# Latent attention: one accumulator for the softmax sums in place of two

**Profile.** One profiled execution on the slowest core, in us unless ns is written; L12 is line 12 of the kernel. 1 busy time (PEld: TensorE's weight loads), 2 busy tenths in 40 slices (PEclk: granted clock), 3 DMA queues, 4 the chain that ended last, 5 costly groups with the idle time before them and its releaser, 6 DMA issues. The chain is left out here.

```text
span 4069.4 us, 57894 instructions
## 1 busy us (share of the span) xinstructions
PE 3482.5 (86%) x23816; PEld 2681.5 (66%) x23816; DVE 1902.2 (47%) x2600; ACT 1308.2 (32%) x2242; POOL 1111.9 (27%) x751
## 2 busy tenths in 40 slices
PE   7999688689679999977999999898579996959891
PEld 6999344578555555456888888775468885747671
DVE  4220544562255666544255311165344454668883
ACT  3111122533323333332154111063223233437761
POOL 0000223210034444411243454300253551122103
PEclk9999588799879999988999999999799998979995
DMA  6451000532482121043232222124564544579985
GB/s 204 151 158 55 35 10 14 206 114 94 122 269 63 48 69 47 13 143 125 75 88 83 84 85 70 42 54 102 175 211 110 133 124 163 202 247 377 383 328 217
DMA packets 359268, 538.78 MB, mean 132 GB/s; under 512 B 61111, under 2 KB 255479, under 8 KB 356569
## 3 DMA queue, kind: packets, MB, share of 16 engines
q1 hardware_dynamic: 340814, 480.02, 37.9%
q10 hardware_dynamic: 10624, 29.37, 2.1%
q0 software_dynamic: 7568, 25.70, 1.7%
HBM read 395.31 MB, written 139.69 MB: 131 GB/s over the span
## 5 line engine op out<-in xcount | busy, mean ns | idle before, releaser
L2322 PE MATMUL mx_ps_p<-mx_wh,h 128*128 128x512 f32 x1280 | 397.7, 392 | 0.0
L1881 ACT ACTIVATE la_pt<-la_ps_s 128x1024 f32<-128x1024 f32 x160 | 163.7, 1023 | 375.2 <-PE la_ps_s L1843 375.2
L2322 PEld LDWEIGHTS mx_ps_p<-mx_wh,h 128*128 128x128 f32 x1280 | 242.0, 189 | 50.4
L1795 POOL TENSOR_TENSOR la_accp<-la_accp,la_pt 128x1024 f32<-128x1024 f32 x80 | 195.0, 2438 | 229.4 <-ACT la_pt L1881 229.4
L1843 PE MATMUL la_ps_s<-la_q,la_k 104*128 104x512 f32 x960 | 254.1, 400 | 2.6 <-DVE la_q L1924 2.6
L2322 PE MATMUL mx_ps_p<-mx_wl,h 128*128 128x512 f32 x640 | 250.5, 391 | 0.0
L2315 PE MATMUL mx_ps_p<-h,mx_wh 128*128 128x512 f32 x768 | 238.6, 392 | 0.0
L1843 PEld LDWEIGHTS la_ps_s<-la_q,la_k 104*128 104x128 f32 x960 | 176.8, 190 | 72.2 <-issue 22.4
L373 PE MATMUL fi_ps_p<-fi_wh,fi_hh 128*128 128x352 f32 x640 | 209.2, 327 | 0.2 <-issue 0.2
L373 PE MATMUL fi_ps_p<-fi_wl,fi_hh 128*128 128x352 f32 x640 | 205.1, 321 | 0.0
L373 PE MATMUL fi_ps_p<-fi_wh,fi_hl 128*128 128x352 f32 x640 | 205.1, 320 | 0.0
(11 more groups left out here) (634 smaller groups left out, 8369.1 us busy)
## 6 DMA issues: line engine op xcount, KB each, us to landing
fi_l<-in_w_ada_dram SPq DMA_DIRECT2D x24, 1024.0 KB, 5.7
land<-in_moe_w_gate_dram SPq DMA_DIRECT2D x22, 1024.0 KB, 12.6
land<-in_moe_w_up_dram SPq DMA_DIRECT2D x22, 1024.0 KB, 15.3
land<-in_moe_w_down_dram SPq DMA_DIRECT2D x22, 1024.0 KB, 12.8
mx_w<-in_w_in_dram SPq DMA_DIRECT2D x16, 1024.0 KB, 5.5
mx_w<-in_w_in_dram SPq DMA_DIRECT2D x32, 512.0 KB, 4.6
dl_row<-rows SPq DMA_DIRECT2D x32, 512.0 KB, 4.9
yb<-ex_y SPq DMA_DIRECT2D x32, 512.0 KB, 10.6
```

The costliest lines, as they stand in the source:

```text
L1795: gp.tensor_tensor(a, pt[(t - 1) % NPT][:] if k == 1 else a, pt[t % NPT][:], ALU.add).then_inc(*pool.did(f"acc_{t}"))
L1881: act.activation(pt[t % NPT][:], ps[t % 2][:], ACT.Exp, scale=scale).then_inc(*act_s.did(flat(o)))
L2322: mm = te.matmul(ps[bank[n] // 2][:, bank[n] % 2, :], a, b, start=k == 0 and m == 0, stop=k == KT - 1 and m == 2)
```

**Old kernel.**

- time, median of 3 runs: 4059.33 us (4059.01 to 4060.01)
- profiled execution, its own time: 4071.61 us
- its span: 4069.4 us
- busy in the span: TensorE (PE): 3482.5 us, 86%
- VectorE (DVE): 1902.2 us, 47%
- ScalarE (ACT): 1308.2 us, 32%
- GpSimd (POOL): 1111.9 us, 27%

**Reference program.**

```python
def block_attention(q, k, v):
    ...
    def one(qblk):
        s = jnp.einsum('bqhd,bkhd->bhqk', qblk, k).astype(jnp.float32) * scale
        p = jax.nn.softmax(s, axis=-1).astype(v.dtype)
        return jnp.einsum('bhqk,bkhd->bqhd', p, v)
```

**Patch.** One accumulator per unit takes the place of two. GpSimd and VectorE add to it in turn, each waiting for the other's last addition; VectorE's step 2 becomes an addition where it was a copy. The product with ones is made once for each head of the pair in place of twice. Which engine adds which step stays as it was.

```diff
-        acc = [[st.sb(f"acc{e}{b}", [P, 2, BANK]) for b in range(2)] for e in ("p", "v")]
+        acc = [st.sb(f"acc{b}", [P, 2, BANK]) for b in range(2)]
...
                     gp.wait_ge(*act_s.at(f"e_{t}"))
                     if k > 1:
-                        gp.wait_ge(*pool.at(pool_order[pool_order.index(f"acc_{t}") - 1]))
-                    a = acc[0][h % 2][:]
+                        gp.wait_ge(*acc_of(t - 1).at(f"acc_{t - 1}"))
+                    a = acc[h % 2][:]
                     gp.tensor_tensor(a, pt[(t - 1) % NPT][:] if k == 1 else a, pt[t % NPT][:], ALU.add).then_inc(*pool.did(f"acc_{t}"))
...
                         te.wait_ge(*pool.at(f"acc_{h * nk + 9}"))
-                        te.wait_ge(*dve.at(f"acc_{h * nk + 8}"))
                         sh_free(te, o)
-                        for e in range(2):
-                            for hd in range(2):
-                                mm = te.matmul(sh[hd * VC:(hd + 1) * VC, 0, :], ones[:], acc[e][h % 2][:, hd, :], start=e == 0, stop=e == 1)
+                        for hd in range(2):
+                            mm = te.matmul(sh[hd * VC:(hd + 1) * VC, 0, :], ones[:], acc[h % 2][:, hd, :], start=True, stop=True)
...
                         ve.wait_ge(*act_s.at(f"e_{t}"))
-                        a = acc[1][h % 2][:]
-                        if k == on_dve[0]:
-                            if h >= 2:
-                                ve.wait_ge(*pe.at(f"u_{h - 2}"))
-                            op = ve.tensor_copy(a, pt[t % NPT][:])
-                        else:
-                            ve.wait_ge(*dve.at(f"acc_{t - 3}"))
-                            op = ve.tensor_tensor(a, a, pt[t % NPT][:], ALU.add)
+                        a = acc[h % 2][:]
+                        ve.wait_ge(*pool.at(f"acc_{t - 1}"))
+                        op = ve.tensor_tensor(a, a, pt[t % NPT][:], ALU.add)
```

**Forecast.** The prediction took TensorE to bound latent attention: 13.9 us off its list, less at most a few tenths for the waits, with VectorE's added 8.6 us fitting in its idle time, gave 4046 us, range 4043 to 4051 us.

**After the run.** New time over old: 0.9975, so close to no change.

| | before | with the change |
|---|---|---|
| median of 20 runs, taken side by side | 4059.36 us (4046.74 to 4069.06) | 4048.59 us (4035.65 to 4063.35) |
| ratio | | 0.9975, 95% interval 0.9964 to 0.9986 |
| span of the profiled execution | 4069.4 us | 4043.5 us |
| latent attention, first load issued to last store issued | 1182.4 to 1756.0: 573.6 us | 1168.9 to 1728.7: 559.8 us |

The kernel became faster by 10 us (0.0025 x 4059.36), between 5.7 and 14.6 us by the interval. The stage itself, read from the two traces, is shorter by 13.8 us, which lies inside that interval.

What follows compares the result with a forecast made beforehand.

Steps and rivals of the forecast that it cites:

- TensorE bounds the stage: Latent attention's steady part: TensorE is busy 64.03 of 65 us, so work leaving its list shortens the stage almost one for one.
- The size of the gain: TensorE in latent attention: one of two products with ones leaves each unit's list, 16 x 0.87 = 13.9 us.
- the chain costs next to nothing: New waits between GpSimd's six and VectorE's three additions per unit: at most a few tenths of a us.
- VectorE's time: VectorE's step 2: an addition of 1.22 us for a 0.68 us copy, 0.54 us more per unit, 8.6 us in all.
- The predicted 4046 us: Whole kernel's time with nearly the full gain taken; faster was given chance 0.86, within 0.2% 0.10, slower 0.04.
- the forecast range: Whole kernel's time with the change: 4043 to 4051 us.

**Why the prediction was right, and where one term was off.**

**The main cause.** The stage is shorter because TensorE makes one product with ones for each unit in place of two. With that product left out alone, and no chain, the stage took 559.8 us, as with the change; with the chain alone and both products kept it took 573.8 us, against 573.6 before. Kernels with the same list for TensorE differed by at most 0.7 us in the stage, so its 13.8 us are clear. In the whole kernel the change brought 10 us (ratio 0.9975, interval 0.9964 to 0.9986), and the chain with both products is at 0.9993 (0.9978 to 1.0008); these two intervals overlap, so the cause rests on the stage.

**That TensorE bounds the stage** was read from one row: 64.03 of 65 us busy at the full granted clock, with VectorE at 42.56 and GpSimd at 29.27. It held: afterwards TensorE is at 64.04 of 65 us, with less to do for each unit.

**The size of the gain** was put at 0.87 us for each of 16 units, 13.9 us, from the distance between starts of neighbouring products (1434.58, 1435.46, 1436.32). Measured are 0.86 us per unit (479.0 - 466.1 us over 15 distances) and 13.8 us for the stage. It was right to use the distance and not the busy time of one group of four, 1.08 us, which would have given 16 x 1.08 = 17.3 us: in the trace the groups overlap, as the first began at 1434.58 us and was busy until 1435.66 us, 0.2 us after the second had begun.

**That the chain costs next to nothing** was argued from two distances: GpSimd ended step 4 at 1442.96 us, 3.4 us before VectorE came to step 5, and VectorE ended step 5 at 1447.60 us, just ahead of GpSimd's step 6. The cost held, though one meeting was overlooked: the trace of the kernel before has GpSimd's step 9 begin at 1423.90 us, half a microsecond before VectorE's step 8 ended at 1424.42 us. There the new order does hold GpSimd up. With the change it waits for VectorE in step 9 of 7 of the 16 units (and once in step 3 of the first); in the unit read, the exponential that it needs was done at 1405.90 us and GpSimd began at 1406.66 us, after VectorE's addition had ended at 1406.52 us. That costs the kernel nothing, as nobody waits for the sum: it was ready at 1409.37 us, and the product with ones began at 1416.66 us, two steps into the next unit. In all GpSimd idled no longer before its additions than it did (299.0 us, against 312.0). Even doubled additions on VectorE, 58.4 us of work, made the span from the first to the last product only 6.7 us longer.

**VectorE's time was the term that was off.** The prediction gave VectorE 8.6 us more, for the 16 copies that become additions. That part came as foreseen, 48 additions of 1.217 us (58.4 us) in place of 38.9 us of additions and 11.0 us of copies. But its busy time fell, from 1902.2 to 1896.2 us, because another instruction lost 15.3 us: the multiply by the reciprocals, 1.645 us on the mean before and 0.686 us after. In the kernel before with one wait added, GpSimd's step 9 behind VectorE's step 8, the multiply fell to 0.685 us likewise, so the new order causes it. It is the same meeting of the two engines at 1424 us in the trace of the kernel before, where the prediction, which saw none, didn't look. It did no harm, since VectorE is off the path.

**The predicted 4046 us** lies 2.6 us below the measured median of 4048.59 us. The runs of one kernel spread over 22 us (before) and 28 us (with the change), so this rest can't be given to any step. That the median came so close is luck in part: the interval of the gain, 5.7 to 14.6 us, is by itself wider than the 8 us of the forecast range. A large part of such spread can come from stages that have nothing to do with the change: window attention alone was 13.6 us apart in the two traces, at a granted clock of 0.76 and 0.81.

**What to carry to other kernels.**

Find the engine that is full in the stage, and price what leaves its list by the distance between starts of neighbours, not by busy time. A new wait between two other engines was free here in two cases: where the work waited for was done before the other came to it, and where the one that waits has time until somebody reads its result. Look up both ends in the timeline, and for every wait, not for some. When a change is as small as the spread of the runs, compare the stage's length in two traces where the granted clock is the same, and not the spans.

**What the runs showed of the hardware.**

VectorE and GpSimd held each other up, and who came first decided at whose cost. This is the timeline at the end of a unit in the kernel before:

```profile
1423.21 1.21 DVE L1938 TENSOR_TENSOR la_accv<-la_accv,la_pt 128x1024 f32<-128x1024 f32 x1
...
1423.90 2.77 POOL L1795 TENSOR_TENSOR la_accp<-la_accp,la_pt 128x1024 f32<-128x1024 f32 x1 [3.03 <-ACT la_pt L1881]
...
1424.34 2.88 DVE L1953 TENSOR_TENSOR la_og<-la_og,la_sm 128x512 f32<-128x512 f32 x1
```

And this with the change (the first line is the exponential of step 9, done at 1405.90 us):

```profile
1404.88 1.02 ACT L1879 ACTIVATE la_pt<-la_ps_s 128x1024 f32<-128x1024 f32 x1 [1.80 <-PE la_ps_s L1843]
1405.30 1.22 DVE L1931 TENSOR_TENSOR la_acc<-la_acc,la_pt 128x1024 f32<-128x1024 f32 x1
...
1406.43 0.69 DVE L1946 TENSOR_TENSOR la_og<-la_og,la_sm 128x512 f32<-128x512 f32 x1
1406.66 2.71 POOL L1795 TENSOR_TENSOR la_acc<-la_acc,la_pt 128x1024 f32<-128x1024 f32 x1 [3.70 <-DVE la_acc L1931]
```

Before, GpSimd's addition began inside VectorE's and took 2.77 us where 2.38 us is usual; VectorE's multiply began behind it and ended at 1427.22 us, 0.55 us after GpSimd did. With the change the multiply is first and takes 0.69 us, and GpSimd's addition is only 0.3 us longer than usual. Before, 7 of the 16 multiplies took 2.88 us, one in every second unit. In the six units between those, the same kernel had the other order by itself, and with it the other lengths:

```profile
1457.71 0.68 DVE L1953 TENSOR_TENSOR la_og<-la_og,la_sm 128x512 f32<-128x512 f32 x1
1457.92 2.73 POOL L1795 TENSOR_TENSOR la_accp<-la_accp,la_pt 128x1024 f32<-128x1024 f32 x1 [4.76 <-ACT la_pt L1881]
```

With GpSimd's step 9 made to wait for VectorE's step 8, and all else as before, no multiply took longer than 0.69 us.

The Trainium skill says of this, in SBUF — State Buffer under "Who interferes with whom" and "Summary: rules for kernel authors", that a VectorE instruction with two inputs in SBUF (the on-chip working memory) contends with a GpSimd instruction that reads SBUF, and that the one that comes first holds the port while the other is blocked. By that rule, the trace agrees: the kernel gives VectorE's addition and multiply and GpSimd's addition two SBUF inputs each, and the lengths turn over with the order, 2.88 and 0.69 us.
